# Norm statistics: the last tile added in PSUM by TensorE instead of by two VectorE sums

**Profiler page.** How to read it: one execution, slowest core, us unless ns; L and a number is a source line. 1 busy time by engine, 2 the same in 40 slices (tenths; PEclk the granted TensorE clock), 3 DMA queues, 4 the chain that set the end, 5 groups by cost and what they waited for, 6 DMA issues and landing times. The chain is left out here.

```text
span 1671.3 us, 31662 instructions
## 1 busy us (share of the span) xinstructions
PE 1543.9 (92%) x12527; PEld 1444.3 (86%) x12529; DVE 765.9 (46%) x1496; ACT 609.9 (36%) x1218; POOL 321.3 (19%) x406
## 2 busy tenths in 40 slices
PE   6999497999999999999997799987899999999997
PEld 6999366999999999998996667664889999999996
DVE  4479573443333323443456566765343333323344
ACT  3532372342222222234456566654242222222122
POOL 2700441420000001221304154430340000000220
PEclk9999598899999999989998799997889999999997
DMA  5532002223333333322643140003213233333221
GB/s 154 149 86 71 2 2 71 81 63 88 88 88 88 88 105 87 87 50 77 160 105 77 57 151 2 2 16 113 76 51 89 87 87 88 88 97 93 83 67 54
DMA packets 246634, 132.46 MB, mean 79 GB/s; under 512 B 41588, under 2 KB 244456, under 8 KB 246344
## 3 DMA queue, kind: packets, MB, share of 16 engines
q1 hardware_dynamic: 242728, 124.37, 26.2%
q0 software_dynamic: 3808, 6.77, 1.4%
HBM read 124.81 MB, written 10.43 MB: 81 GB/s over the span
## 5 line engine op out<-in xcount | busy, mean ns | idle before, releaser
L222 PE MATMUL ps<-x_hi,w_hi 128*128 128x272 f32 x2224 | 466.0, 291 | 14.5 <-DVE w_lo L239 7.7
L226 PE MATMUL ps<-x_hi,w_lo 128*128 128x272 f32 x2224 | 462.9, 290 | 0.0
L224 PE MATMUL ps<-x_lo,w_hi 128*128 128x272 f32 x2224 | 461.0, 289 | 0.0
L232 ACT ACTIVATE w_hi<-w_raw 128x1024 fp32r<-128x1024 f32 (+1 forms) x179 | 199.5, 1115 | 569.8 <-PE ps L226 560.8
L239 DVE TENSOR_TENSOR w_lo<-w_raw,w_hi 128x1024 fp32r<-128x1024 f32 (+1 forms) x167 | 223.7, 1339 | 345.7 <-ACT w_hi L232 345.7
L222 PEld LDWEIGHTS ps<-x_hi,w_hi 128*128 128x128 f32 x2224 | 352.5, 190 | 19.7 <-issue 7.2
L224 PEld LDWEIGHTS ps<-x_lo,w_hi 128*128 128x128 f32 x2224 | 352.1, 190 | 0.0
L226 PEld LDWEIGHTS ps<-x_hi,w_lo 128*128 128x128 f32 x2224 | 349.8, 190 | 0.0
L222 PE MATMUL ps<-h_hi,w_hi 128*128 128x272 f32 x704 | 145.9, 288 | 0.0
L226 PE MATMUL ps<-h_hi,w_lo 128*128 128x272 f32 x704 | 145.7, 288 | 0.0
L224 PE MATMUL ps<-h_lo,w_hi 128*128 128x272 f32 x704 | 145.2, 288 | 0.0
(11 more groups left out here) (441 smaller groups left out, 2103.1 us busy)
## 6 DMA issues: line engine op xcount, KB each, us to landing
w_raw<-in_ffn_w_gate SPq DMA_DIRECT2D x44, 512.0 KB, 3.7
w_raw<-in_ffn_w_up SPq DMA_DIRECT2D x44, 512.0 KB, 3.7
w_raw<-in_ffn_w_down SPq DMA_DIRECT2D x32, 704.0 KB, 4.2
w_raw<-in_ab_w_in SPq DMA_DIRECT2D x17, 512.0 KB, 4.1
w_raw<-in_c_w_in SPq DMA_DIRECT2D x13, 512.0 KB, 3.9
w_raw<-in_c_w_in SPq DMA_DIRECT2D x16, 256.0 KB, 3.2
w_raw<-in_c_w_out SPq DMA_DIRECT2D x32, 128.0 KB, 2.7
w_raw<-in_ab_w_in SPq DMA_DIRECT2D x10, 256.0 KB, 3.7
```

The lines of the kernel that those rows point to most:

```text
L222: pe.matmul(out, c.w_hi[:, slot, k, :], x_hi[:, k0 + k, cols], start=first, stop=False)
L224: pe.matmul(out, c.w_hi[:, slot, k, :], x_lo[:, k0 + k, cols], start=False, stop=False)
L226: last = pe.matmul(out, c.w_lo[:, slot, k, :], x_hi[:, k0 + k, cols], start=False, stop=end)
L232: return act.activation(c.w_hi[:, slot, 0:kt, :], c.w_raw[:, slot, 0:kt, :], ACT.Copy, scale=scale)
```

**Timings so far.**

- time, median of 3 runs: 1672.92 us (1669.81 to 1675.24)
- the profiled execution: 1673.08 us, span 1671.3 us
- PE busy: 1543.9 us (92%)
- PE weight loads busy: 1444.3 us (86%)
- DVE busy: 765.9 us (46%)
- ACT busy: 609.9 us (36%)
- POOL busy: 321.3 us (19%)
- mean granted TensorE clock: 0.944 of full

**Computes.**

```python
def layernorm(x, g, b):
    xf = x.astype(F32)
    mu = jnp.mean(xf, -1, keepdims=True)
    var = jnp.mean(jnp.square(xf - mu), -1, keepdims=True)
    return ((xf - mu) * lax.rsqrt(var + LN_EPS) * g + b).astype(x.dtype)
...
        xp = layernorm(ALPHA * xp + mp, ln1_g[layer], ln1_b[layer])
        xs = layernorm(ALPHA * xs + ms, ln1_g[layer], ln1_b[layer])
        xp = layernorm(ALPHA * xp + swiglu(xp, ffn_w_gate[layer], ffn_w_up[layer], ffn_w_down[layer]),
                       ln2_g[layer], ln2_b[layer])
        xs = layernorm(ALPHA * xs + swiglu(xs, ffn_w_gate[layer], ffn_w_up[layer], ffn_w_down[layer]),
                       ln2_g[layer], ln2_b[layer])
```

**Change tried.** The two sums of the last tile on VectorE go, and so do the three matmuls that nobody reads. TensorE starts with the tokens of the two sums over tiles 0 to 6 and with their two mean matmuls, then adds the tokens of tile 7 and of its squares to the same PSUM columns. The two mean matmuls of the next stage take tile 7 instead of the sum, and add to what the earlier ones left.

```diff
-    def dve_last_sums(self, dve):
-
-        self.sum_x(dve, KT - 1)
-        self.sum_sq(dve, KT - 1)
-
-    def pe_tokens(self, pe, x, at):
+    def pe_tokens(self, pe, x, at, first, last):
 
         c = self.c
         for i in range(CHUNKS):
             pe.matmul(c.ps[0:TOK, STAT, at + i:at + i + 1], x[:, i * TOK:(i + 1) * TOK], c.k("mean")[:, 0:1],
-                      start=at + i == 0, stop=at + i == 2 * CHUNKS - 1, skip_group_check=True)
+                      start=first and i == 0, stop=last and i == CHUNKS - 1, skip_group_check=True)
 
     def pe_moments(self, pe):
 
-        keep_running(self.c, pe, MEAN, 3)
-        pe.wait_ge(self.x_summed, KT - 1)
-        self.pe_tokens(pe, self.c.x_sum, 0)
-        pe.wait_ge(self.sq_summed, KT - 1)
-        self.pe_tokens(pe, self.c.sq_sum, CHUNKS)
+
+        c, n = self.c, KT - 1
+        pe.wait_ge(self.x_summed, n - 1)
+        self.pe_tokens(pe, c.x_sum, 0, True, False)
+        pe.wait_ge(self.sq_summed, n - 1)
+        self.pe_tokens(pe, c.sq_sum, CHUNKS, False, False)
+        for h in range(2):
+            pe.matmul(c.ps[:, MEAN + h, 0:HALF], c.k("mean"), c.x_sum[:, h * HALF:(h + 1) * HALF], start=True, stop=False, skip_group_check=True)
+        self.wait_tile(pe, n)
+        self.pe_tokens(pe, c.xT[:, n, :], 0, False, False)
+        pe.wait_ge(self.squared, n + 1)
+        self.pe_tokens(pe, self.sq[:, n % 2, :], CHUNKS, False, True)
...
-            last = pe.matmul(c.ps[:, MEAN + h, 0:HALF], c.k("mean"), c.x_sum[:, h * HALF:(h + 1) * HALF], start=True, stop=True)
+            last = pe.matmul(c.ps[:, MEAN + h, 0:HALF], c.k("mean"), c.xT[:, KT - 1, h * HALF:(h + 1) * HALF], start=False, stop=True,
+                             skip_group_check=True)
...
-                moments.dve_last_sums(dve)
...
-                moments.dve_last_sums(dve)
```

**Estimate beforehand.** The prediction took TensorE's program order at four norms as the bound: 1.2 us later at each, 5 us in all, plus 0 to 1 us a norm for the clock. It forecast 1679 us, range 1674 to 1685.

**Effect.** Run time went up by 0.53%.

The kernel after takes 1681.32 us (median of seven runs, 1680.50 to 1683.86), the kernel before 1673.62 us in the same comparison: 7.7 us more, a ratio of 1.0053 with a 95% interval of 1.0042 to 1.0065. The profiled span is 1679.2 us against 1671.3 us, 7.9 us more.

What follows compares the result with a forecast made beforehand.

Steps and rivals of the forecast that it cites:

- The sign: Whole kernel: slower, chance 0.56, against 0.37 for within 0.3% and 0.07 for faster by over 0.3%.
- the mechanism: At the ends of the output projections and mixers, TensorE's program order sets the time: 1.2 us later at each.
- the clock: At each norm, twice as many thin matmuls may lower TensorE's granted clock before they end: 0 to 1 us.
- TensorE's program order behind its last unit: Last norm: four token groups and two mean matmuls take 5.1 us, from 1640.74 to about 1645.9, against 1644.66.
- VectorE's two sums of 0.7 us cost less than they look: Last norm: only about 1.8 us lie between the end of the unit's issue and the first tokens.
- two more groups and two mean matmuls end 1.2 us later at each norm: Behind TensorE's last unit: 4 x 1.01 + 1.03 = 5.1 us; four times 1.2 us is 5 us.
- something other than TensorE sets the barrier: At each norm's barrier, only VectorE's 0.7 us are saved; then about 1670 us; no chance of its own given.

**Why the prediction was right, and where it was short.**

The prediction was 1679 us (1674 to 1685), slower, 6 us over the 1672.92 us known then; the measured time is 1681.32 us, 7.7 us over before. The sign, the range and the mechanism held; one term of the sum, the clock, was too small.

**The main cause: TensorE's program order behind its last unit.** At each of the four norms TensorE now has four groups of thin matmuls (the tokens) and two mean matmuls to do between its last unit and the barrier, one after the other. Before it had two groups, behind about 1.8 us filled with three matmuls that nobody reads. (The four places are the ends of the two output projections and of the two down projections; the prediction calls the latter mixers.) The stretch from the unit to the next stage grew from 4.87 to 6.55 us at the last norm, and by 6.8 us in all four; that is most of the 7.9 us by which the profiled span grew. Of the 1.7 us at each norm, 1.1 us is the length of the order at full clock, 4.4 us in all; the rest is the clock, below. Without the two added groups alone (the sums of seven tiles left out of the statistics), the kernel took 1669.53 us, 3.1 us less than before (ratio 0.9984, 0.9975 to 0.9994). With four dense matmuls in their place it took 1676.07 us, 6.5 us more by the medians, and the stretch had grown by 6.6 us in four norms: what is added to TensorE's order there is paid about in full.

**That VectorE's two sums of 0.7 us cost less than they look: right.** With both sums put back beside TensorE's new program, unused, the kernel took 1681.94 us, ratio 1.0051 against 1.0053 for the kernel after: there they hide wholly behind TensorE. In the kernel before they did hold TensorE up: the kernel that does without the two sums and without the two added groups was 0.74 us a norm shorter, half of what the two sums take. At the last norm VectorE waits 5.8 us for the norm's first step, where it waited 2.6 us before. The waits of the kernel after and of the kernel before from there (engine, operation, releaser, us in total, times, longest):

```profile
DVE norm_var L521 <- ACT norm_m L559: 5.8, 1, 5.8
```

```profile
DVE norm_var L518 <- ACT norm_m L556: 2.6, 1, 2.6
```

**That two more groups and two mean matmuls end 1.2 us later at each norm: right within 0.1 us.** Where the clock happened to hold to the last token, in the profile with VectorE's sums put back, the stretch of the last norm took 5.96 us, 1.09 us more than before. Four times that is 4.4 us.

**That something other than TensorE sets the barrier, which would have given 1670 us: did not happen.** TensorE's wait between its last token and the next stage is the same at each norm in both kernels, 1.06, 0.97, 1.36 and 0.95 us in the order of the run: the next stage moves with TensorE's last token.

**The clock: the term that was sized too small.** The prediction put 0 to 1 us a norm on it, but its forecast of 6 us left it about 1 us in all beside the 5 us of the order; the traces show some 3 us, inside the bracket and three times the part that was summed. The granted clock fell inside the last group of tokens at all four norms, which took 1.65 to 1.82 us in place of 1.12 us (0.53 to 0.70 us each, 2.4 us in sum). At the last norm the next stage's mean matmuls and what follows ran at the lower clock as well, 5.50 in place of 4.80 us up to the first scaling. The prediction had counted nothing there. It gave the fall of the clock to the added thin matmuls and did not ask what the three dense ones that go were doing. Two runs show that the clock costs time of this size. The kernel before without only its three matmuls that nobody reads took 1677.04 us, 4.4 us more (ratio 1.0026, 1.0016 to 1.0036), its clock falling inside the tokens at two norms. The kernel after with dense matmuls in the place of the two added groups (which are left out), of nearly the same length (2.75 against 2.94 us up to the tile's tokens), took 1676.07 us, 5.2 us less than the kernel after, its clock at 1.00 through all tokens; 0.8 us of this is the shorter work, and at two norms the clock held past the barrier too, which it had not done in the kernel before.

The change thus did two things to TensorE that the diff does not say: it lengthened what is done in order behind the last unit, and it put thin matmuls where dense ones had stood. The two are not cleanly additive (4.4 us for the order and the 4.4 us that the missing dense matmuls cost by themselves make more than 7.7 us), since the place where the clock falls differs between norms and between executions of one kernel: in the profile with VectorE's sums put back it fell well inside the last group at two norms, and at its very end or behind it at the two others. So 4.4 us for the order and 3 us for the clock are a reading of these profiles, not constants of the kernel.

The Trainium skill, page "TensorE: Matmul & The Clock Gate", section "LDWEIGHTS (loading the stationary operand)", says that a weight load costs by its number of columns, about columns / 1.2 ns. For 68 columns an estimate by it is 57 ns. The trace agrees at full clock: 16 instructions of a group follow each other in 0.95 us, 59 ns each, though each moves a single column. At half the clock, late in the last group of the kernel after, they start 113 to 114 ns apart. No run varied the number of columns, so that it sets the pace is not shown. The same page of the Trainium skill, section "🔬 Part 1: The HAM clock gate (the "warmup" mystery)", names two effective clocks, 1.2 and 2.4 GHz, and calls the state with the lower one idle. The two levels agree with the 0.50 and 1.00 granted here; the word idle does not fit this case, since at the first norm of the kernel after the clock fell in a stretch in which the records show TensorE busy for 2.00 of 2.00 us, as they do for the 2 us ahead of it.

**What to carry to other kernels.**

When work moves from an engine that waits to the engine that everybody waits for, write down that engine's instructions in order from its last real work to the barrier, and add them up: here taking away two VectorE sums of 0.7 us was worth about 0.75 us a norm, and the two TensorE groups that replaced them take 1.9 us. A matmul that nobody reads can be load-bearing: before deleting or replacing one, read the granted clock in the stretches behind it. And a thin matmul is not a cheap one: here a group of 16 single-column instructions takes 0.95 us, about as long as four dense ones of 272 columns (1.00 us).

**What the runs showed of the hardware that was not expected.**

Three dense matmuls (1.5 us) behind the last unit, whose results are not used, were worth 4.4 us over four norms (2.7 to 6.0 us by the interval; the traces place 2.5 us of it): without them, at the last norm, the granted clock fell to 0.73 on average in a stretch of 2 us in which TensorE was busy for 1.95 us by the records, and stayed at 0.50 into the next stage. With four dense matmuls in the place of the two added thin groups of the kernel after, at the first norm, the clock was still at 1.00 between 324 and 326 us, across a barrier in which TensorE was idle for half of the stretch.
